# Hybrid decoder block on eight cores: list rows issued ahead of weight pieces, one table on its own semaphore, one weight chunk behind a modulation piece

## What was changed

It has three parts. First, `pool_w(1)`, with the small loads of `triub` and `wrb`, moves from ahead of chunk 0's loop into it, to group 4, so that it stands behind `pool_ada(18)` and ahead of `pool_ada(19)`; the wait for v(0,3) ahead of it is gone. Second, `tk_first` becomes two semaphores: unit 0's table has its own, the tables of units 1 to 5 share the other. Third, pieces (1, 0) and (1, 1) are asked for ahead of quarter 2's rows instead of between the rows of quarters 2 and 3, and piece (2, 0) moves from behind the last rows to behind the first five token gathers, so that four pieces of expert 2 stand there instead of three.

```diff
-            pool.wait_ge(mm_done, plan.number["v", 0, 3])
-            pool_w(1)
-            pool.dma_start(out=triub[:], in_=triu_d).then_inc(pool_const, 16)
-            pool.dma_start(out=wrb[:], in_=wr_d.rearrange("(k p) n -> p k n", p=128)).then_inc(pool_const, 16)
             for c in range(NCH):
                 if 1 <= c < NCH - 1:
                     pool_w(c + 1)
                 for g in range(NT):
+                    if c == 0 and g == TPQ:
+                        pool_w(1)
+                        pool.dma_start(out=triub[:], in_=triu_d).then_inc(pool_const, 16)
+                        pool.dma_start(out=wrb[:], in_=wr_d.rearrange("(k p) n -> p k n", p=128)).then_inc(pool_const, 16)
                     for n in ada_before(c, g):
                         if n + 2 < 8 * NAP:
                             pool_ada(n + 2)
...
             for b in range(NQ):
-                for e, i in (((0, 0), (0, 1)), ((0, 2), (0, 3)), ((0, 4), (0, 5), (1, 2), (1, 3), (1, 4), (1, 5)), ((1, 0), (1, 1)))[b]:
+                for e, i in (((0, 0), (0, 1)), ((0, 2), (0, 3)), ((0, 4), (0, 5), (1, 2), (1, 3), (1, 4), (1, 5), (1, 0), (1, 1)), ())[b]:
                     pool_kept(e, i)
                 pool.wait_ge(place_ready, b + 1)
...
             pool.wait_ge(pool_const, 32)
-            pool_kept(2, 0)
...
                 if u < NSU:
-                    pool.wait_ge(tk_first, 16 * NSU)
+                    pool.wait_ge(tk_first[min(u, 1)], 16 if u == 0 else 16 * (NSU - 1))
...
-                for i in (1, 2, 3):
+                for i in range(4):
                     pool_kept(2, i)
...
-                    sp.dma_start(out=tk[:, u, :], in_=list_d[row:row + 128, :])._wait_ge(tk_clear, 1).then_inc(tk_first, 16)
+                    sp.dma_start(out=tk[:, u, :], in_=list_d[row:row + 128, :])._wait_ge(tk_clear, 1).then_inc(tk_first[min(u, 1)], 16)
```

More of the change, by code:

```diff
@@ L245, in build @@
         w_in_place, copied = [sem(f"w_in_place{j}") for j in range(NPC)], [sem(f"copied{j}") for j in range(NPC)]
-        units_ready, gate2_in, hg_clear, tk_clear, tk_first = (sem(n) for n in ("units_ready", "gate2_in", "hg_clear", "tk_clear", "tk_first"))
+        units_ready, gate2_in, hg_clear, tk_clear = (sem(n) for n in ("units_ready", "gate2_in", "hg_clear", "tk_clear"))
+        tk_first = [sem(f"tk_first{j}") for j in range(2)]
         tk_full, hg_full = [sem(f"tk_full{j}") for j in range(8)], [sem(f"hg_full{j}") for j in range(NHG)]
```

## The program it belongs to

```
mod = silu(c) @ w_ada + b_ada                 # shift1, scale1, gate1, shift2, scale2, gate2
h   = modulate(rms_norm(x), shift1, scale1)
proj = h @ w_in                               # 2048 x 5120: u, v | three conv parts
y_a = u * (causal 128-token mixing of the normed v, 8 heads)
y_b = bg * (3-tap causal conv of cg * xin)
x   = x + gate1 * (concat(y_a, y_b) @ w_out)
h   = modulate(rms_norm(x), shift2, scale2)
# experts: top-1 of 4 groups, top-2 of its 8 experts; 32 experts of width 512
x   = x + gate2 * sum over the 2 experts of gate * (silu(h @ wg) * (h @ wu)) @ wd
out = modulate(rms_norm(x), shift_f, scale_f)
```

## The kernel as it stood

| | us |
|---|---|
| median of 3 runs | 2675.4 (2672.74 to 2677.59) |
| the profiled execution | 2661.81 |
| span of its slowest core, core 5 | 2660.2 |
| spans of cores 0 to 7 | 2612.7, 2634.5, 2611.2, 2619.3, 2616.1, 2660.2, 2650.2, 2597.3 |
| PE, DVE, POOL, ACT busy on core 5 | 1873.5, 1288.2, 759.9, 435.2 |

### Profiler output for the unedited kernel

How to read it: one execution, slowest core, us unless ns; L and a number is a source line. 1 busy time by engine, 2 the same in 40 slices (tenths; PEclk the granted TensorE clock), 3 DMA queues, 4 the chain that set the end, 5 groups by cost and what they waited for, 6 DMA issues and landing times.

```text
span 2660.2 us, 27879 instructions; the slowest of 8 cores (2597.3 to 2660.2 us)
## 1 busy us (share of the span) xinstructions
PE 1873.5 (70%) x9672; PEld 844.4 (32%) x9672; DVE 1288.2 (48%) x1742; ACT 435.2 (16%) x568; POOL 759.9 (29%) x705
## 2 busy tenths in 40 slices
PE   0247999999999988178666766673567666676633
PEld 0123444444444444033333322231233222233210
DVE  0145535333336776614544545442345454455588
ACT  1143121000001322121111111110011111111122
POOL 0000000000000011234555545542255555544300
PEclk9668999999999999588787878887787788788865
DMA  9898676877785678969999797899999999999498
GB/s 186 159 250 140 120 133 123 149 138 128 141 138 182 201 178 176 152 110 163 169 181 180 142 187 145 147 174 181 166 173 173 177 174 179 177 173 173 146 323 325
DMA packets 118086, 454.39 MB, mean 171 GB/s; under 512 B 51880, under 2 KB 55336, under 8 KB 71360
## 3 DMA queue, kind: packets, MB, share of 16 engines
q0 software_dynamic: 92560, 348.68, 74.6%
q1 hardware_dynamic: 25392, 103.94, 12.6%
HBM read 1098.49 MB, written 77.71 MB: 442 GB/s over the span
## 4 chain that ended last, share of the span: by engine, by line
DMA 46%; PE 31%; DVE 10%; issue 6%; POOL 4%; ACT 1%; another core or an unknown queue 1%; SPq 0%; DVEq 0%; POOLq 0%; ACTq 0%
DMA w<-w_gate_up,widx 33%; PE ps L931 24%; DVE w L1190 4%; DMA wa<-w_ada 4%; DMA yy<-y_scr 3%; PE ps L1253 3%; POOL w L1097 3%; DMA xb<-x 2%; DMA yf<-x 1%; PE ps L1275 1%; PE ps L891 1%; DMA w<-w_down,widx 1%; DMA list_scr<-recs,place 1%; DVE tq L800 1%
## 5 line engine op out<-in xcount | busy, mean ns | idle before, releaser
L1253 PE MATMUL ps<-w,hgT 128*128 128x512 bf16 x2112 | 621.8, 456 | 426.0 <-DVE w L1190 423.7
L1190 DVE COPY w<-w 128x4096 bf16<-128x4096 bf16 x360 | 432.6, 1232 | 349.7 <-DMA w<-w_gate_up,widx 278.9
L1253 PEld LDWEIGHTS ps<-w,hgT 128*128 128x128 bf16 x2112 | 224.8, 111 | 784.6 <-issue 643.2
L1097 POOL DMA_INDIRECT w<-w_gate_up,widx x240 | 258.1, 1076 | 511.9 <-DVE w L1190 448.0
L931 PE MATMUL ps<-h,wc 128*128 128x512 bf16 x1536 | 339.5, 382 | 0.0
L1275 PE MATMUL ps<-w,aT 128*128 128x512 bf16 x1056 | 243.1, 384 | 6.1 <-DVE w L1190 6.1
L931 PE MATMUL ps<-wo,yT 128*128 128x512 bf16 x1024 | 231.0, 385 | 1.2 <-DVE yT L675 1.2
L1212 DVE TENSOR_TENSOR av<-sg,ps 128x512 bf16<-128x512 f32 x66 | 45.4, 688 | 349.6 <-ACT sg L1178 349.6
L931 PEld LDWEIGHTS ps<-h,wc 128*128 128x128 bf16 x1536 | 148.6, 98 | 188.7 <-issue 21.2
L1200 DVE SCALAR_TENSOR_TENSOR ysb<-ps,tk,gate 128x512 bf16<-128x512 f32 x264 | 186.5, 745 | 36.1 <-PE ps L1275 34.5
L1178 ACT ACTIVATE sg<-ps 128x512 f32<-128x512 f32 x66 | 39.4, 598 | 987.0 <-PE ps L1253 987.0
(11 more groups left out here) (174 smaller groups left out, 1549.3 us busy)
## 6 DMA issues: line engine op xcount, KB each, us to landing
wa<-w_ada POOLq DMA_DIRECT2D x64, 1024.0 KB, 10.5
xb<-x SPq DMA_DIRECT2D x16, 1024.0 KB, 7.1
x_scr<-xb SPq DMA_DIRECT2D x16, 1024.0 KB, 14.1
x1t<-x_scr SPq DMA_DIRECT2D x16, 1024.0 KB, 24.9
yy<-y_scr SPq DMA_DIRECT2D x16, 1024.0 KB, 26.2
out<-ft POOLq DMA_DIRECT2D x16, 1024.0 KB, 11.1
wc<-w_c POOLq DMA_DIRECT2D x8, 1536.0 KB, 11.5
w<-w_gate_up POOLq DMA_DIRECT2D x12, 1024.0 KB, 20.1
```

What stands on the lines that cost most here:

```text
L1097: pool.indirect_dma_start(out=kept[0][i][:, :], out_offset=None, in_=rows, in_offset=bass.IndirectOffsetOnAxis(ap=widx[:, u - NSU, i:i + 1 ...
L1190: dve.tensor_copy(out=home_of(u, i)[:], in_=kept[0][i][:]).then_inc(copied[i], 1)
L1253: m = pe.matmul(ps[half][:], lhsT=hgT[u % 2][:, 4 * i + k, :], rhs=w[:, k, half * DE:(half + 1) * DE], start=(i == 0 and k == 0), stop=(i ...
```

## Timing with the edit

The edit saved 0.61% of the run time.

The changed kernel takes 2657.0 us, median of 11 runs, beside 2676.8 us, median of 11, for the kernel before. The ratio is 0.9939 [0.9922, 0.9956]: 16.3 us faster, between 11.8 and 20.9.

What follows compares the result with a forecast made beforehand. Bound: 46% of the span transfers, mostly streamed expert weights, and 31% TensorE; edits only start that stage earlier. Gains 6 + 7 + 7 = 20 us off the median 2675.4 gave 2655, range 2643 to 2671.

Steps and rivals of the forecast that it cites:

- Piece 18: First projection: TensorE's 9.09 us wait for this modulation piece goes, a wait for normalised rows partly replaces it; gain 6 us.
- Rival 4: First projection: piece 18 still comes late or the squares do; part one gives 0, the rest 14: 2661, chance 0.07.
- Own semaphore: Expert start: gather 0 waits only for unit 0's table and goes earlier; gain 7 us, bounds 4 and 9.
- Two pieces ahead of the rows: List rows before the experts: SP's table reads start sooner; gain 7 us, between 0 and 16.
- Rival 1: List rows come no earlier, since engines are never idle and order alone frees nothing: gain 13, 2662, chance 0.19.
- Rivals 2 and 3: List rows come later, piled behind pieces: 7 us later, 2672, chance 0.12; or 29 later, 2691, chance 0.06.
- (2,0) behind the gathers: Expert start: one more piece there costs at most 8.9 us, which fits in idle DMA time; no gain counted.
- second hole: TensorE's 55.61 us wait between the last rank matmul and the first expert token, forecast to shrink to near 42.
- first read 20 us behind the last row: Sign before the experts: SP's first table read 20 us behind the last row's issue, not 26.8.
- Gather 0: Sign at expert start: the first gather of token rows goes within 2.5 us of SP's first table read.
- The streamed stage: Sign in the 60 units of gathered expert weights: the stage stays as long as before, 1276 us.

Runs made afterwards that it cites:

- changed, two pieces put back: Changed kernel with only pieces (1,0) and (1,1) put back between the rows of quarters 2 and 3; 0.9960 of the kernel before.
- changed, second profile: The changed kernel unaltered, timed and profiled once more as partner of other runs; 0.9941 of the kernel before.
- changed, gate2 late: Changed kernel with SP's 1 MB load of gate2 issued behind the six table reads; 0.9935 of the kernel before.
- two pieces behind gathers: Changed kernel with pieces (1,0) and (1,1) also moved behind the first five gathers; first timing, which gave no ratio.
- the same again: Second run of the changed kernel with pieces (1,0) and (1,1) also behind the first five gathers; 0.9921 of the kernel before.
- both: Changed kernel with pieces (1,0) and (1,1) also behind the gathers and gate2 loaded behind the table reads; 0.9923 of the kernel before.

## Afterwards

### Why the prediction came out as it did, step by step

The total was right, 2655 for 2657, and 20 us for 16.3. Two of the three terms behind it weren't, and a fourth was left out, so that the total came out so near is in part luck.

**Piece 18: 6 us, right.** On core 5 the stretch went from 34.4 to 28.4, and v(0,9) starts 7.55 us behind the norm's start (226.89 to 234.44), where 7.7 was taken from the quarter before. The mean over the cores is 5.1. It reached the last rows whole, as shown above, and in time it is 5.6 us alone, in an interval from 0 to 12. Rival 4 falls.

**Own semaphore: 7 us, mis-sized.** Alone it is 0, below the bound of 4, and 1.6 to 3.7 once (2,0) is away. I took it from SP's issue time, as though the first table were in 2.1 us behind its own issue. That 2.1 was the gap behind the sixth read, issued up to 1138.4, and (2,0) lands at 1103.3 + 34.5 = 1137.8 in the kernel before:
```profile
L417 POOL DMA_DIRECT2D w<-w_gate_up x1: 585/585/585, 1103.3 to 1103.3; - x1
...
DMA to landing us min/median/max: 34.5/34.5/34.5
```
The row to ask was this one, the landing of the last piece asked for ahead of the wait; it wasn't among the rows I chose.

**Two pieces ahead of the rows: 7 us, mis-sized.** They bring SP's read 1 to 3 us forward and the first token 0 to 1.9. My working let them take engine time that the rows would otherwise wait for, and so far it holds: the last row's packet comes 6.5 to 9.2 us sooner. The step that failed is the next, that SP goes 1.8 us behind the last packets. In the changed kernel the second piece was in 8.5 us before the read, and the read still waited for the rows' semaphore, as the last section shows. Rival 1, that order frees nothing, gave the right time for this move by itself, for another reason than the engines being busy. Rivals 2 and 3 fall: nothing came later. Two readings of the earlier trace rows were loose as well. Between 1088 and 1104 the queues don't go one to one, 259 packets against 364; and SP's queue moves 22.8 packets a us there against 47.2 alone, about half its pace and not a third.

**(2,0) behind the gathers: 0 us, missed.** It won 6.0. I asked what the move costs behind the gathers, and that was hidden as forecast (57.2 to 58.3 us to the first streamed fetch, with three pieces or four). I didn't ask what the piece had cost where it stood, in front of six small reads.

**The sum of the second hole.** 14 us were forecast for it and 9.5 came (40.4, the mean of before and piece 18 alone, to 30.9; 42.8 to 31.5 on core 5). Two terms too large were partly paid by one left out. SP's first read 20 us behind the last row, as written, came true on core 5 (20.0); over the cores it went from 26.5 to 28.2 down to 21.8 and 23.0, and the move priced at 0 has some 2 to 3 us of that, as much as the two pieces. Gather 0 came 3.5 us behind the read for 2.5. The streamed stage on core 5 stayed as it was.

**How the parts add.** Part one alone saves 5.6, part three alone 6.4, part two alone 0.3, together 12.3; all three saved 16.3. The difference is within the intervals. The profiles suggest a place for it: the own semaphore has a worth only when nothing else holds the first table.

### What to carry to other kernels

When a small read is waited for, list every transfer asked for before it on any queue and look at when each lands; here the gather that waited for one table went 1.0 us after a weight piece that had nothing to do with it, and the gather that waited for all six 1.7 to 3.4 us after it. A semaphore of its own was worth nothing until that piece was moved. Ask of a moved transfer first what it costs where it stands, and only then whether its new place hides it. And count the completions that a wait still lacks, not only the bytes: here they set SP's read once the bytes were through.

### What the runs showed of the hardware that was not expected

The engines were silent while the rows' completion was still out. These are windows of core 0 and then core 4 of the changed kernel, with SP's reads on core 0 between them (columns as above; the last two are DMA share and GB/s):
```profile
1104.00:1109.00 5.00, 0.00 (x0) 0.00 (x0) 4.93 (x3) 0.00 (x0) 1.64 (x1) 0.50 0.53 141
1109.00:1120.00 11.00, 0.00 (x0) 0.00 (x0) 8.73 (x21) 0.00 (x0) 0.00 (x0) 0.50 0.00 0
```
```profile
1122.34 2.69 SPq L1143 DMA_DIRECT2D tk<-list_scr  x6
```
```profile
1119.00:1130.00 11.00, 0.00 (x0) 0.00 (x0) 0.00 (x0) 0.00 (x0) 0.00 (x0) 0.50 0.00 0
```
From 1109 on no DMA engine of core 0 moves a byte, yet SP's wait for the 32 scatters and its own stores ends 13 us later; on core 4 it is silent from 1119 and the reads go at 1130.6. SP's other waits were over: its own last stores were in at 1099.9 on core 0 (1101.7 on core 5, 16 us ahead of the read), and VectorE had cleared the tables' tile at 1093.2. So it is the scattered rows that are late. In the kernel before the same stretch of core 0 hid this under the two pieces:
```profile
1110.00:1120.00 10.00, 0.00 (x0) 0.00 (x0) 9.69 (x10) 0.00 (x0) 0.00 (x0) 0.50 1.15 131
```
It is why my account in packets could not come out: what the rows wait for at the end isn't engine time. The silence is there without the pieces too, as two windows of core 5 of the kernel with both pieces behind the gathers show (second profile), whose reads go at 1112.62:
```profile
1106.00:1109.00 3.00, 0.00 (x0) 0.00 (x0) 2.96 (x2) 0.00 (x0) 0.00 (x0) 0.50 0.01 1
1109.00:1112.50 3.50, 0.00 (x0) 0.00 (x0) 3.43 (x3) 0.00 (x0) 0.00 (x0) 0.50 0.00 0
```
The silence isn't empty: the increments of the rows' semaphore `scattered` arrive in it. Each of the 32 scatters adds 16, so the sixteen of quarters 2 and 3 add 256. The table has, from the traces and as means over the cores: when the last row packet (under 512 bytes, q0) was through, how long SP's read came after it, and how many increments were still to come at that packet (some of the earlier increments have no record).

| kernel | last row issue to last row packet | from there to SP's read | increments still to come |
|---|---|---|---|
| before | 24.0 | 2.5 | 35 |
| two pieces ahead alone | 17.1 | 8.3 | 122 |
| (2,0) behind gathers alone | 21.0 | 3.5 | 63 |
| both moves of part three | 14.5 | 8.6 | 170 |
| changed, two pieces put back | 21.5 | 3.5 | 66 |
| changed | 12.3 | 9.6 | 172 |
| changed, second profile | 13.6 | 9.4 | 187 |
| changed, gate2 late | 6.0 | 13.1 | 224 |
| two pieces behind gathers | 5.5 | 5.8 | 97 |
| the same again | 7.3 | 5.1 | 85 |
| both | 2.2 | 5.3 | 85 |

In every line the increments still to come, divided by the time to the read, give 14 to 20 a us. So each pair with and without the two pieces ahead of the rows (lines 1 and 2, 3 and 4, 5 and 6) shows the bytes through 6.5 to 9.2 us sooner and 5.1 to 6.1 us of it spent waiting for increments that had piled up. In the changed kernel all 256 are still to come at the last row's issue, on every core; at that pace they alone take 13 to 18 us (an estimate from the table). With both pieces behind the gathers quarter 2's rows go earlier and 167 and 178 are left. What sets the pace, the write to memory, the completion itself or the software queue's own bookkeeping, was not tried and stays open.
